# Row numbers of a gather converted on their own, and small products that hold high and low parts side by side

**Trace summary.** How to read it: one execution, slowest core, us unless ns; L and a number is a source line. 1 busy time by engine, 2 the same in 40 slices (tenths; PEclk the granted TensorE clock), 3 DMA queues, 4 the chain that set the end, 5 groups by cost and what they waited for, 6 DMA issues and landing times.

```text
span 1413.5 us, 19758 instructions
## 1 busy us (share of the span) xinstructions
PE 1384.6 (98%) x7146; PEld 1182.4 (84%) x7146; DVE 1160.2 (82%) x963; ACT 963.1 (68%) x843; POOL 61.8 (4%) x79
## 2 busy tenths in 40 slices
PE   9999999999999998999999999999999999999996
PEld 8998888889988886888888888888888888888885
DVE  5886555568786986988988998898898888888897
ACT  6575444464755775777877777777787777777775
POOL 2001000000000020100000000010000000002000
PEclk9999999999999999999999999999999999999999
DMA  9835655556255999999999999999999999999992
GB/s 260 278 125 198 201 195 178 180 177 184 85 207 210 338 377 324 357 391 382 367 394 383 348 395 391 379 367 395 382 366 394 384 357 382 393 378 371 394 395 118
DMA packets 210231, 437.47 MB, mean 309 GB/s; under 512 B 10792, under 2 KB 58000, under 8 KB 210192
## 3 DMA queue, kind: packets, MB, share of 16 engines
q1 hardware_dynamic: 205776, 423.28, 82.7%
q0 software_dynamic: 4416, 13.65, 2.7%
HBM read 429.03 MB, written 7.87 MB: 309 GB/s over the span
## 4 chain that ended last, share of the span: by engine, by line
PE 80%; issue 11%; DVE 4%; DMA 3%; SPq 1%; ACT 1%; POOL 1%; POOLq 0%; ACTq 0%; DVEq 0%
PE ps L1693 38%; PE ps L1472 25%; PE ps L1436 6%; PE ps L1441 3%; PE ps L1454 2%; PE ps L1404 2%; PE ps L1712 2%; DVE w_lo L836 1%; DMA raw<-in_w_in 1%; DMA row_ids<-token_id,where_u 1%; PE ps L1596 1%; DVE xn L952 1%; DMA arena<-normed_rows,row_of_slot 1%; PE ps L1665 1%; POOL row_ids L502 1%
## 5 line engine op out<-in xcount | busy, mean ns | idle before, releaser
L836 DVE TENSOR_TENSOR w_lo<-raw,w_hi 128x2048 fp32r<-128x2048 f32 x397 | 907.9, 2290 | 128.9 <-ACT w_hi L548 127.5
L548 ACT CAST w_hi<-raw 128x2048 fp32r<-128x2048 f32 x397 | 759.5, 1916 | 185.3 <-PE ps L1693 86.4
L1693 PE MATMUL ps<-w_hi,u_both 128*128 128x512 f32 x1792 | 448.7, 393 | 0.8 <-ACTq L756 0.8
L1693 PEld LDWEIGHTS ps<-w_hi,u_both 128*128 128x128 f32 x1792 | 332.8, 188 | 68.5 <-ACTq L756 1.0
L1472 PE MATMUL ps<-w_hi 128*128 128x512 f32 x1072 | 268.1, 393 | 0.0
L1693 PE MATMUL ps<-w_lo,u_both 128*128 128x512 f32 x896 | 240.2, 390 | 0.0
L1472 PEld LDWEIGHTS ps<-w_hi 128*128 128x128 f32 x1072 | 200.5, 189 | 40.6
L1693 PEld LDWEIGHTS ps<-w_lo,u_both 128*128 128x128 f32 x896 | 168.3, 188 | 35.9
L1472 PE MATMUL ps<-w_lo,w_hi 128*128 128x512 f32 x536 | 143.4, 390 | 0.0
L1472 PEld LDWEIGHTS ps<-w_lo,w_hi 128*128 128x128 f32 x536 | 100.6, 188 | 21.0
L1436 PE MATMUL ps<-u_both,w_hi 128*128 128x512 f32 x352 | 83.8, 390 | 0.6 <-DVE u_both L849 0.6
(11 more groups left out here) (303 smaller groups left out, 927.8 us busy)
## 6 DMA issues: line engine op xcount, KB each, us to landing
raw<-in_moe_w_up SPq DMA_DIRECT2D x112, 1024.0 KB, 7.9
raw<-in_moe_w_down SPq DMA_DIRECT2D x111, 1024.0 KB, 7.0
raw<-in_moe_w_gate SPq DMA_DIRECT2D x110, 1024.0 KB, 7.4
raw<-in_w_in SPq DMA_DIRECT2D x24, 1024.0 KB, 6.5
raw<-in_ffn_w_gate SPq DMA_DIRECT2D x11, 1024.0 KB, 5.5
raw<-in_ffn_w_up SPq DMA_DIRECT2D x11, 1024.0 KB, 5.7
raw<-in_ffn_w_down SPq DMA_DIRECT2D x11, 1024.0 KB, 4.9
raw<-in_w_out SPq DMA_DIRECT2D x8, 1024.0 KB, 5.0
```

The costliest lines, as they stand in the source:

```text
L548: a.copy(w_hi[pair(n)][:, :], raw[raw_of(n)][:, :]).then_inc(hi_done, 1)
L836: v.tensor_tensor(w_lo[pair(n)][:, :], raw[raw_of(n)][:, :], w_hi[pair(n)][:, :].bitcast(F32), ALU.subtract).then_inc(lo_done, 1)
L1693: ins = T.matmul(ps[:, bank, :], u_[xa][:, half * a + k, 0:P], w(wa)[:, k, :], start=(xa, wa, a, k) == (0, 0, 0, 0), stop=(wa, a, k) == (1 ...
```

**Old kernel.**

| what | value |
|---|---|
| time, median of 3 runs (lowest to highest) | 1415.88 us (1415.05 to 1417.54) |
| profiled execution, its own time | 1415.07 us |
| its span in the trace | 1413.5 us |
| PE busy | 1384.6 us (98%) |
| PEld busy | 1182.4 us (84%) |
| DVE busy | 1160.2 us (82%) |
| ACT busy | 963.1 us (68%) |
| POOL busy | 61.8 us (4%) |
| HBM traffic, mean over the span | 309 GB/s |
| HBM traffic in slices 15, 16 and 17 of 40 (35.3 us each) | 377, 324, 357 GB/s |
| highest slice | 395 GB/s |

**Reference program.**

```python
z = h @ w_in                                   # 8 of its columns are the gates of the mLSTM heads
if_pre = z[..., o0:o0 + 2 * ML_HEADS].astype(jnp.float32) + ml_b_if.astype(jnp.float32)
...
logits = (t @ w_router).astype(jnp.float32)    # (256, 1024) @ (1024, 8)
top_val, top_idx = lax.top_k(logits, TOP_K)
top_w = jax.nn.softmax(top_val, axis=-1)
gates = jnp.sum(jax.nn.one_hot(top_idx, N_EXPERTS, dtype=jnp.float32) * top_w[..., None], axis=1)
out = jnp.zeros((B * S, D), jnp.float32)
for e in range(N_EXPERTS):
    out = out + gates[:, e:e + 1] * swiglu(t, w_gate[e], w_up[e], w_down[e]).astype(jnp.float32)
```

**Patch.** The conversion of the row numbers from float to integer is split: the first half (the rows to scatter to) is converted in item 0's first looped block, right behind the `pick_rows(0)` that makes it, and the second half where the whole was converted before. The semaphore `where_s` is now counted up twice, and GpSimd waits for its second count ahead of the last gathers.

In the narrow products the high and low parts of eight columns stand side by side in one buffer, sixteen columns for each slice of the depth. One matmul with that buffer takes the place of two, so that a slice has two matmuls in place of three, and also the product of low by low is in the sum. The result has sixteen rows, eight from the high and eight from the low parts of the weights. In `small_back` the transposes become matmuls with `fold`, a 16x8 matrix of two identities, which add the two. GpSimd makes `fold` at the start, and TensorE waits for the constants in `small_back`.

```diff
@@
-        small_hi = sb("small_hi", [P, SMALL + P], F32R)
-        small_lo = sb("small_lo", [P, SMALL + P], F32R)
+        small_both = sb("small_both", [P, 2 * SMALL + P], F32R)
         small_raw = sb("small_raw", [P, SMALL + P])
-        smallT = sb("smallT", [E, S])
+        smallT = sb("smallT", [2 * E, S])
+        fold = sb("fold", [2 * E, E])
@@
+        columns = lambda part, a, b: small_both[:, 2 * a:2 * b].rearrange("p (k h n) -> p k h n", h=2, n=E)[:, :, part, :]
+        raw_columns = lambda a, b: small_raw[:, a:b].rearrange("p (k n) -> p k n", n=E)
+
+        def small_cast(a, first, last):
+            return a.copy(columns(0, first, last), raw_columns(first, last))
+
+        def small_rest(v, first, last):
+            return v.tensor_tensor(columns(1, first, last), raw_columns(first, last),
+                                   columns(0, first, last).bitcast(F32), ALU.subtract)
@@ GpSimd
                             channel_multiplier=1).then_inc(first_consts, 1)
+            pool.wait_ge(first_consts, 1)
             g.memset(block_a[:, :, :], 0.0).then_inc(block_zero, 1)
             g.memset(block_x[:, :, :], 0.0).then_inc(block_zero, 1)
+            g.tensor_tensor(fold[:, :], ident[0:2 * E, 0:E], ident[0:2 * E, E:2 * E], ALU.add)
@@
             pool.sem_inc(pool_seen, 1)
+            pool.wait_ge(where_s, 2)
             for c in range(2):
@@ ScalarE
-                    a.copy(small_hi[:, SMALL0:], small_raw[:, SMALL0:]).then_inc(small_hi_s, 1)
+                    a.copy(small_both[:, 2 * SMALL:], small_raw[:, SMALL:])
+                    small_cast(a, SMALL0, SMALL).then_inc(small_hi_s, 1)
@@ VectorE
-                v.tensor_copy(smallT[:, :], ps[0:E, 3, 0:S]).then_inc(smallT_s, 1)
+                v.tensor_copy(smallT[:, :], ps[0:2 * E, 3, 0:S]).then_inc(smallT_s, 1)
@@
             def all_rows():
                 pick_rows(2)
-                v.tensor_copy(where_u[:, :, :], where_f).then_inc(where_s, 1)
+                v.tensor_copy(where_u[:, 2:4, :], where_f[:, 2:4, :]).then_inc(where_s, 1)
@@
                 if first == MOE0:
                     block(2, 0)
                     pick_rows(0)
+                    v.tensor_copy(where_u[:, 0:2, :], where_f[:, 0:2, :]).then_inc(where_s, 1)
                     l_(17)
                     block(3, 6)
                     rows_of_others()
@@ TensorE
                 for k in range(KD):
-                    c = small_at(which) + k * E
+                    c = 2 * (small_at(which) + k * E)
                     pe.wait_ge(u_hi_s, KD * m + k + 1)
-                    T.matmul(ps[:, 3, 0:S], small_hi[:, c:c + P], u_hi[:, k, :], start=k == 0, stop=False)
-                    T.matmul(ps[:, 3, 0:S], small_lo[:, c:c + P], u_hi[:, k, :], start=False, stop=False)
+                    T.matmul(ps[:, 3, 0:S], small_both[:, c:c + P], u_hi[:, k, :], start=k == 0, stop=False)
                     if k > 0:
                         pe.wait_ge(u_lo_s, KD * m + k)
-                        T.matmul(ps[:, 3, 0:S], small_hi[:, c - E:c - E + P], u_lo[:, k - 1, :], start=False, stop=False)
+                        T.matmul(ps[:, 3, 0:S], small_both[:, c - 2 * E:c - 2 * E + P], u_lo[:, k - 1, :], start=False, stop=False)
@@
                 pe.wait_ge(smallT_s, i)
+                pe.wait_ge(consts_s, 1)
                 for t in range(TT):
-                    ins = T.transpose(ps[:, SM, t * E:(t + 1) * E], smallT[:, t * P:(t + 1) * P], ident[0:E, 0:E])
+                    ins = T.matmul(ps[:, SM, t * E:(t + 1) * E], smallT[:, t * P:(t + 1) * P], fold[:, :], start=True, stop=True)
```

More of the change, by code:

```diff
@@ L730, in _ @@
             act.wait_ge(rest_small_loaded, 32)
-            a.copy(small_hi[:, 0:SMALL0], small_raw[:, 0:SMALL0]).then_inc(small_hi_s, 1)
+            small_cast(a, 0, SMALL0).then_inc(small_hi_s, 1)
             with act.Fori(0, FFN_STEPS // 2) as it:
@@ L901, in mixer @@
                     dve.wait_ge(small_hi_s, 1)
-                    v.tensor_tensor(small_lo[:, SMALL0:], small_raw[:, SMALL0:], small_hi[:, SMALL0:].bitcast(F32),
-                                    ALU.subtract).then_inc(small_lo_s, 1)
+                    small_rest(v, SMALL0, SMALL).then_inc(small_lo_s, 1)
                 else:
@@ L1100, in _ @@
             dve.wait_ge(small_hi_s, 2)
-            v.tensor_tensor(small_lo[:, 0:SMALL0], small_raw[:, 0:SMALL0], small_hi[:, 0:SMALL0].bitcast(F32),
-                            ALU.subtract).then_inc(small_lo_s, 1)
+            small_rest(v, 0, SMALL0).then_inc(small_lo_s, 1)
             with dve.Fori(0, FFN_STEPS // 2) as it:
@@ L1364, in small_product @@
                 for k in range(KD):
-                    c = small_at(which) + k * E
+                    c = 2 * (small_at(which) + k * E)
                     pe.wait_ge(u_hi_s, KD * m + k + 1)
-                    T.matmul(ps[:, 3, 0:S], small_hi[:, c:c + P], u_hi[:, k, :], start=k == 0, stop=False)
-                    T.matmul(ps[:, 3, 0:S], small_lo[:, c:c + P], u_hi[:, k, :], start=False, stop=False)
+                    T.matmul(ps[:, 3, 0:S], small_both[:, c:c + P], u_hi[:, k, :], start=k == 0, stop=False)
                     if k > 0:
                         pe.wait_ge(u_lo_s, KD * m + k)
-                        T.matmul(ps[:, 3, 0:S], small_hi[:, c - E:c - E + P], u_lo[:, k - 1, :], start=False, stop=False)
+                        T.matmul(ps[:, 3, 0:S], small_both[:, c - 2 * E:c - 2 * E + P], u_lo[:, k - 1, :], start=False, stop=False)
                 pe.wait_ge(u_lo_s, KD * (m + 1))
-                T.matmul(ps[:, 3, 0:S], small_hi[:, c:c + P], u_lo[:, KD - 1, :], start=False, stop=True).then_inc(small_ps, 1)
+                T.matmul(ps[:, 3, 0:S], small_both[:, c:c + P], u_lo[:, KD - 1, :], start=False, stop=True).then_inc(small_ps, 1)
             def small_back(i, signal):
                 pe.wait_ge(smallT_s, i)
+                pe.wait_ge(consts_s, 1)
                 for t in range(TT):
-                    ins = T.transpose(ps[:, SM, t * E:(t + 1) * E], smallT[:, t * P:(t + 1) * P], ident[0:E, 0:E])
+                    ins = T.matmul(ps[:, SM, t * E:(t + 1) * E], smallT[:, t * P:(t + 1) * P], fold[:, :], start=True, stop=True)
                 ins.then_inc(signal, 1)
```

**Estimate beforehand.** TensorE, with matmuls busy for 98% of the span, was taken as the bound; 7.3 + 0.6 + 0.9 + 0.5 - 0.4 = 8.9 us, less about one for later weight waits, gave 1408.0 us, between 1405.8 and 1411.5 us.

**Effect.** Run time went down by 0.77%.

| | before | after |
|---|---|---|
| time, median | 1416.26 us (1415.05 to 1417.54, 4 runs) | 1405.56 us (1403.96 to 1406.90, 4 runs) |
| ratio, 95% interval | | 0.9923 (0.9908 to 0.9939) |
| span of the profiled execution | 1413.5 us | 1402.4 us |

The kernel became 10.7 us faster. The time before is now the median of four runs; the forecast started from that of three, 1415.88 us. The forecast was 1408.0 us in a range of 1405.8 to 1411.5 us: the measured time lies 0.2 us under its lower end.

A forecast was written before the change was run, and what follows sets the result against it.

The forecast's parts named there:

- The whole 7.3 us should go: At the transposes of item 1's gathered rows: TensorE's wait of 7.28 us vanishes, as the chain starts some 33 us earlier.
- The narrow products: Products at the router and in the mixers: 0.6 us at the router, 0.9 in layer 1, half a microsecond in layer 0.
- The fold: In the narrow products: folding matmuls, one more small copy and one more small conversion give back some 0.4 us.
- later waits for weights, for which I take off about one: TensorE's later waits on the weight stream may take up some of the gain; about one us deducted.
- The way to a slower kernel: TensorE waits in layer 0 for later constants, weights turn 7 us into later waits: about 1419 us; slower has chance 0.03.

**Why the prediction was right in its direction and too small in its size.**

- **"The whole 7.3 us should go": right.** In the kernel before, TensorE's next weight load was due at 548.64 us and started at 555.88 us. The rows that it transposes there came out of a chain of GpSimd and DMA work, 35 us long, that began with the conversion of the row numbers. That conversion was done late, together with one of numbers needed only at the end. After, the chain starts two blocks earlier and there is no wait. With the conversion moved alone and the narrow products left as they were, the kernel took 1407.73 us in place of 1416.10 us. This is the main cause of the measured outcome: 8.4 of 10.7 us, the wait itself and the slow clock behind it.
- **The step that failed: the wait was priced at its own length, 7.3 us.** Left out was the clock that the wait costs. Behind it the granted clock was 0.50 (1.2 GHz) for the eight transposes and 0.53 for eight more matmuls. From the start of these transposes to TensorE's next transposes of hidden values it took 5.52 us before and 3.62 us after, at a clock of 1.00 (2.4 GHz) and for the same instructions: 1.9 us on top of 7.24. With only TensorE kept busy in the wait, by 60 matmuls without use added to the kernel before, the transposes still started 7.04 us behind the time they were due, but the clock stayed at 1.00, the stretch took 3.45 us and the kernel 1414.06 us against 1416.49 us. The Trainium skill's page "TensorE: Matmul & The Clock Gate", in Part 1 under "What's actually happening", says that the throttled clock of 1.2 GHz is the default state and activity releases it to 2.4 GHz. By that rule an idle wait leaves a slow stretch behind; the trace agrees, 0.50 behind the wait and 1.00 where it was filled.
- **The narrow products: right in kind, a little small.** The forecast had 1.6 us net. The new products without the moved conversion brought 2.0 us (interval 0.6 to 3.3), and the two profiles differ by 2.36 us ahead of the gathered rows (such a pair can be off by one or two microseconds, see the last section). In layer 0 the dense part started 0.9 us earlier (125.9 against 126.8 us) where half a microsecond was forecast. In layer 1's mixer the lead grew from 0.94 us at its first transposes (310.40 against 311.34 us) to 1.90 us at the fold (327.38 against 329.28 us), 1.0 us where 0.9 was forecast. At the router the copy of the result started 0.57 us sooner behind the product's start (429.46 - 426.87 against 432.11 - 428.95 us) where 0.6 was forecast, and 0.3 us went back to the fold: from the start of its matmuls, 0.54 us to the next ones, against 0.22 us for the transposes. With the fold of layer 1 taken off as well, these pieces come to some 1.8 us; what is left of the 2.36 us lies within what such a pair can be off. The fold was priced too low: three times 0.3 us where the forecast took off 0.4 us in all.
- **The deduction, "later waits for weights, for which I take off about one": wrong.** None came: over the transposes of hidden values that come once in each block, the lead went from 11.50 us behind the wait to 11.19 us at the last of them, in even steps of some 6 ns. The forecast had put the low 324 GB/s of one slice together with the stall in that slice. Finer windows show that during the stall the stream ran at 396 GB/s; the low stretch is the 11 us in which the scattered token numbers land, 204 GB/s, and TensorE did not wait in it, before or after (see the last section).
- **The way to a slower kernel, TensorE waiting for constants that GpSimd makes later and for weights: not taken.** After, GpSimd's constants are done at 5.0 us, and TensorE wants them at 27.3 us; for the weights see the step before.

The sum by what was measured: 7.24 + 1.90 + 2.36 - 0.31 = 11.2 us between the profiles, which have 11.1; between the medians 10.7 us. The forecast was 7.3 + 1.6 - 1.0 = 7.9 us. Of the 3.3 us between the two sums the clock is 1.9 us, the narrow products 0.8 us (0.4 us by the run with them alone) and the deduction for later waits 0.7 us. With the clock alone added, the forecast would have been 1406.1 us, inside the stated range.

**What to carry to other kernels.**

Price a wait of TensorE as its length plus the slow stretch behind it, to be read in windows of the granted clock: here 1.9 us on a wait of 7.24 us, and 1.7 us on one of 6.65 us in the kernel with the new narrow products alone. What shorter or longer waits cost, no run here shows. Start a long chain of GpSimd and DMA work the moment its own data is there, and look for conversions or copies that tie it to data needed later; once the rows came in time, still earlier brought nothing. A wait that can't be removed can be filled with matmuls without use, but count them as the trace does: 60 records brought 2.4 us, and 120 records, which ran on beyond the end of the wait, cost 5.0 us.

**What the runs showed of the hardware that was not expected.**

A float32 matmul of 128 columns stands in the trace as two matmuls of 0.113 us each (60 calls, 120 records, 13.56 us), while a transpose stands as one (x8 for the eight of the gathered rows). That is why the 60 matmuls meant to fill 7.1 us of TensorE's wait took twice as long, and the kernel with them 1421.06 us in place of 1416.10 us.

While the scatter of 256 token numbers twice over lands, four indirect DMAs of one element per row, the DMA engines move little more than half of what they moved before, for 11 us, and their busy share stays near 1. The rows below give a stretch in us, its length, the busy times of PE, PEld, DVE, ACT and POOL, the granted clock, the DMA share and GB/s. In the kernel before, the second one starts 1 us behind the last scatter's issue (528.99 us) and ends at about its landing:

```profile
520.00:530.00 10.00, 10.00 (x47) 8.28 (x46) 8.72 (x9) 7.15 (x7) 8.07 (x4) 1.00 1.08 369
530.00:541.00 11.00, 11.00 (x50) 9.11 (x49) 10.17 (x6) 7.47 (x5) 0.00 (x0) 1.00 1.00 204
```

The kernel after:

```profile
494.00:505.00 11.00, 11.00 (x50) 9.12 (x49) 10.47 (x8) 7.79 (x5) 0.00 (x0) 1.00 1.01 192
505.00:520.00 15.00, 15.00 (x70) 12.40 (x69) 12.18 (x13) 10.06 (x7) 3.49 (x2) 1.00 0.97 362
```

In a kernel before with only the conversion moved, and one block less far than in the kernel after, the low stretch moved with the chain: 205 GB/s over 514 to 525 us. The first time of each row is the length and the second TensorE's busy time, the same: TensorE did not wait, presumably since weights already in the buffers bridged it. The Trainium skill's page "DMA: Bandwidth & Descriptors", under "Specifications", wants transfers of 512 B or more for line rate and says that smaller ones become a read, a change and a write; the scatter's elements of 4 B are of that kind, and the traces agree in direction, 204 and 192 GB/s, though no run here shows the reads and writes of single elements or parts them from the rest of the chain.

The start of the experts' first product differs between profiles of kernels whose mixers are the same: 442.1, 442.9, 443.5, 443.8 and 444.2 us with the old products, 439.8 and 441.3 us with the new. A difference of one or two microseconds ahead of that point can't be read from one pair of profiles.
